# Bias rows doubled into the result buffers, and a slab ring of nineteen places instead of seventeen

## The diff under test

The buffer `row` is gone. The kv and q biases are doubled into `kv_q`, where the two results stand later; the other three, with the two head-norm gains, into `sides`, which also holds `lru_g`, `sg_lru` and `sg_attn`. `add_bias` reads the bias from its destination and writes the sum over it. Each of the seven steps (one load, six copies) is now two DMAs. The third buffer for squares gets a home of its own. The ring has 19 places; since 12 of them stay set aside for the last twelve query slabs, the row places for gathers go from 39 to 41.

```diff
-RING = 17
+RING = 19
...
-        row = sb("row", [P, N_ROW])
...
-        kv = sb("kv", [P, 2 * KV], F32, mid)
         heads = ExitStack()
-        q = sb("q", [P, HALF], F32, heads)
+        kv_q = sb("kv_q", [P, 2 * HALF], F32, heads)
...
+        kv, q = kv_q[:, 0:HALF], kv_q[:, HALF:2 * HALF]
...
-        sb("after_heads", [P, 4 * HALF], F32, mid)
+        sb("after_heads", [P, 5 * HALF], F32, mid)
...
-        lru_g = sb("lru_g", [P, HALF], F32, mid)
-        merged_t = lru_g[:].rearrange("p (k t) -> p k t", k=KB)
-        sg_lru = sb("sg_lru", [P, HALF], F32, mid)
-        sg_attn = sb("sg_attn", [P, HALF], F32, mid)
-        square_home = [hn, h1, sg_attn]
+        sides = sb("sides", [P, N_ROW - 2 * HALF], F32, mid)
+        lru_g, sg_lru, sg_attn = (sides[:, HALF * n:HALF * (n + 1)] for n in range(3))
+        merged_t = lru_g.rearrange("p (k t) -> p k t", k=KB)
+        third_square = sb("third_square", [P, HALF], F32, mid)
+        square_home = [hn, h1, third_square]
...
-            pool.dma_start(row[0::HALF_P, :], rows[0::HALF_P, :]).then_inc(row_loaded, 16)
+            pool.dma_start(kv_q[0::HALF_P, :], rows[0::HALF_P, 0:2 * HALF]).then_inc(row_loaded, 16)
+            pool.dma_start(sides[0::HALF_P, :], rows[0::HALF_P, 2 * HALF:]).then_inc(row_loaded, 16)
             for n, step in enumerate(ROW_STEPS):
 
-                pool.wait_ge(row_loaded, 16 * (n + 1))
-                pool.dma_start(row[step // 2::step, :], row[0::step, :]).then_inc(row_loaded, 16)
+                pool.wait_ge(row_loaded, 32 * (n + 1))
+                for home in (kv_q, sides):
+                    pool.dma_start(home[step // 2::step, :], home[0::step, :]).then_inc(row_loaded, 16)
...
-                v.scalar_tensor_tensor(out=dst, in0=bank[BANK[name]][:], scalar=factor, in1=rowof(name),
+                v.scalar_tensor_tensor(out=dst, in0=bank[BANK[name]][:], scalar=factor, in1=dst,
                                        op0=ALU.mult, op1=ALU.add).then_inc(sum_read, 1)
```

More of the change, by code:

```diff
@@ L216, in build @@
         heads.close()
+        kv, q = kv_q[:, 0:HALF], kv_q[:, HALF:2 * HALF]
         pairing = ExitStack()
+        sb("beside_pairs", [P, 2 * HALF], F32, pairing)
         pairs = sb("pairs", [P, P + T], F32, pairing)
@@ L220, in build @@
         turned = ExitStack()
+        sb("kv_kept", [P, HALF], F32, turned)
         p_t = sb("p_t", [P, SCORES, P], F32, turned)
@@ L268, in cols, with gain_of @@
             return vec[:, VEC[name]:VEC[name] + n]
-        def rowof(name, n=512, at=0):
-            return row[:, ROW[name] + at:ROW[name] + at + n]
+        def gain_of(name):
+            return sides[:, ROW[name] - 2 * HALF:ROW[name] - 2 * HALF + HEAD_DIM]
         def matof(name, n):
@@ L556, in _ @@
             act.wait_ge(sum_read, READ["lru_g"])
-            a(lru_g[:], lru_g[:], ACT.Gelu_apprx_tanh).then_inc(gated_f, 1)
+            a(lru_g, lru_g, ACT.Gelu_apprx_tanh).then_inc(gated_f, 1)
             first_tap(5)
@@ L576, in _ @@
             act.wait_ge(sum_read, READ["g_lru"])
-            a(sg_lru[:], sg_lru[:], ACT.Tanh, scale=0.5).then_inc(gated_f, 1)
+            a(sg_lru, sg_lru, ACT.Tanh, scale=0.5).then_inc(gated_f, 1)
             for n in range(3, 6):
@@ L585, in _ @@
             act.wait_ge(sum_read, READ["g_attn"])
-            a(sg_attn[:], sg_attn[:], ACT.Tanh, scale=0.5).then_inc(gated_f, 1)
+            a(sg_attn, sg_attn, ACT.Tanh, scale=0.5).then_inc(gated_f, 1)
             act.wait_ge(bias_turned, 1)
@@ L801, in head_norm @@
                     op0=ALU.mult, op1=ALU.mult))
-                chain(v.tensor_tensor(x3, x3, rowof(gain, HEAD_DIM).unsqueeze(1)
+                chain(v.tensor_tensor(x3, x3, gain_of(gain).unsqueeze(1)
                                       .to_broadcast([P, heads, HEAD_DIM]), ALU.mult))
@@ L823, in attention_heads @@
                 dve.sem_inc(head_ready, 1)
-                q3 = head_norm(q[:], 8, 1, "g_q", "rope_q", HEAD_DIM ** -0.5)
+                q3 = head_norm(q, 8, 1, "g_q", "rope_q", HEAD_DIM ** -0.5)
                 do(v.tensor_tensor(q3[:, :, low], rope_tmp[:, 0, :, :], rope_tmp[:, 1, :, :], ALU.subtract))
@@ L879, in _ @@
             gate_product(1)
-            dve.wait_ge(row_loaded, 16 * (len(ROW_STEPS) + 1))
-            add_bias("kv", kv[:], of_near)
+            dve.wait_ge(row_loaded, 32 * (len(ROW_STEPS) + 1))
+            add_bias("kv", kv, of_near)
             dve.wait_ge(sum_read, READ["kv"])
@@ L885, in _ @@
             do(v.memset(stats[:, 0, N_KV:], 1.0))
-            add_bias("q", q[:], of_own)
+            add_bias("q", q, of_own)
             dve.wait_ge(sum_read, READ["q"])
             step.wait()
-            head_squares(q[:], 8, 1)
+            head_squares(q, 8, 1)
             raw(3)
@@ L903, in _ @@
                 square(n)
-            add_bias("lru_g", lru_g[:], of_own)
+            add_bias("lru_g", lru_g, of_own)
             raw(5)
@@ L922, in _ @@
             square(4)
-            add_bias("g_lru", sg_lru[:], of_own)
+            add_bias("g_lru", sg_lru, of_own)
             square(5)
@@ L931, in _ @@
             gate_product(7)
-            add_bias("g_attn", sg_attn[:], of_own)
+            add_bias("g_attn", sg_attn, of_own)
             scan(5)
@@ L942, in _ @@
             dve.wait_ge(slab_used, DONE["o_attn"])
-            v.scalar_tensor_tensor(out=sg_attn[:], in0=sg_attn[:], scalar=1.0, in1=bank[BANK["o_attn"]][:],
+            v.scalar_tensor_tensor(out=sg_attn, in0=sg_attn, scalar=1.0, in1=bank[BANK["o_attn"]][:],
                                    op0=ALU.add, op1=ALU.mult).then_inc(sum_read, 1)
```

## The program it belongs to

```python
proj = xn @ w_in[l] + b_in[l]
lru_x, lru_g, q, k, v, g_lru, g_attn = jnp.split(proj, IN_OFFSETS, axis=-1)
y_lru = rglru_branch(lru_x, lru_g, ...)
...
merged = (jax.nn.sigmoid(g_lru) * (y_lru @ w_o_lru[l])
          + jax.nn.sigmoid(g_attn) * (y_attn @ w_o_attn[l]))
h = h + merged @ w_out[l]
hn = rmsnorm(h, norm_ffn_g[l])
h = h + peer_ffn(hn, peer_w_q[l], peer_b_q[l], peer_sub_keys[l], peer_u[l], peer_v[l])
# in peer_ffn, for each block of tokens:
u = jnp.take(u_emb, eb, axis=0)
act = jax.nn.gelu(jnp.einsum('td,thkd->thk', xb, u).astype(jnp.float32))
vsel = jnp.take(v_emb, eb, axis=0)
return jnp.einsum('thk,thkd->td', (gb * act).astype(vsel.dtype), vsel)
```

## Baseline

| | before |
|---|---|
| time, median of 3 runs | 371.69 us (369.6 to 372.97) |
| profiled execution, its time | 372.57 us |
| span of its slowest core | 370.7 us (cores 365.7 to 370.7) |
| TensorE busy | 240.4 us (65%) |
| VectorE busy | 224.8 us (61%) |
| ScalarE busy | 107.0 us (29%) |
| GpSimd busy | 144.4 us (39%) |
| moved by DMA | 117.20 MB, mean 316 GB/s |
| chain that ended last | DMA 40%, PE 30%, issue 12%, POOL 9% |

### One profiled run, no edit

How to read it: one execution, slowest core, us unless ns; L and a number is a source line. 1 busy time by engine, 2 the same in 40 slices (tenths; PEclk the granted TensorE clock), 3 DMA queues, 4 the chain that set the end, 5 groups by cost and what they waited for, 6 DMA issues and landing times.

```text
span 370.7 us, 3669 instructions; the slowest of 8 cores (365.7 to 370.7 us)
## 1 busy us (share of the span) xinstructions
PE 240.4 (65%) x1246; PEld 111.1 (30%) x1246; DVE 224.8 (61%) x516; ACT 107.0 (29%) x170; POOL 144.4 (39%) x139
## 2 busy tenths in 40 slices
PE   7799999999999799942614613605507209219096
PEld 2475555565633457830101101101001001002031
DVE  2777597959899525777664068573099570460740
ACT  2723589596689313441100001100001100000000
POOL 1001000000000000687576576676476675675840
PEclk9799999999999899985975865955957857757769
DMA  7999999998999999999999999999999999999993
GB/s 164 350 322 355 369 381 327 339 305 272 281 332 324 339 338 320 324 316 330 333 313 313 331 314 337 309 325 321 323 293 324 328 335 322 312 315 321 322 339 125
DMA packets 32148, 117.20 MB, mean 316 GB/s; under 512 B 3704, under 2 KB 3962, under 8 KB 31872
## 3 DMA queue, kind: packets, MB, share of 16 engines
q0 software_dynamic: 18720, 68.49, 56.7%
q1 hardware_dynamic: 13408, 48.46, 39.6%
HBM read 115.33 MB, written 0.26 MB: 312 GB/s over the span
## 4 chain that ended last, share of the span: by engine, by line
DMA 40%; PE 30%; issue 12%; POOL 9%; ACT 4%; DVE 2%; POOLq 0%; SPq 0%; DVEq 0%; ACTq 0%
DMA ring<-v_emb,expert 11%; DMA rows_early<-v_emb,expert 10%; PE bank L1188 7%; DMA rows_in<-u_emb,expert 7%; PE bank L1210 6%; POOL rows_in L451 5%; DMA rows_in<-v_emb,expert 4%; DMA rows_rout<-u_emb,expert 3%; PE bank L1164 3%; PE bank L1326 3%; DMA ib<-x_t 3%; DMA ring<-u_emb,expert 2%; PE bank L1199 2%; PE bank L1223 2%; POOL ring L451 2%
## 5 line engine op out<-in xcount | busy, mean ns | idle before, releaser
L451 POOL DMA_INDIRECT rows_in<-u_emb,expert x21 | 21.0, 999 | 115.7 <-DVE expert L1019 106.9
L1430 PE MATMUL bank<-ring,w_sel 128*64 128x512 f32 x100 | 32.4, 775 | 46.5 <-DVE w_sel L1121 26.0
L1107 DVE CUSTOM_DVE_ANT_0 ring<-ring,x_wide 128x1024 f32<-128x1024 f32 x26 | 31.9, 1226 | 45.3 <-DMA ring<-u_emb,expert 44.6
L622 ACT ACTIVATE acts<-dots 128x8 f32<-128x8 f32 x8 | 1.7, 210 | 157.3 <-DVEq L1110 157.3
L1430 PE MATMUL bank<-rows_early,w_sel 128*64 128x512 f32 x64 | 19.9, 719 | 33.8 <-DVE w_sel L1121 28.7
L1430 PE MATMUL bank<-rows_in,w_sel 128*64 128x512 f32 x76 | 21.7, 700 | 28.8 <-DMA rows_in<-v_emb,expert 17.6
L1107 DVE CUSTOM_DVE_ANT_0 rows_in<-rows_in,x_wide 128x1024 f32<-128x1024 f32 x21 | 25.7, 1225 | 14.4 <-DMA rows_in<-u_emb,expert 14.3
L451 POOL DMA_INDIRECT ring<-u_emb,expert x26 | 24.4, 938 | 23.2 <-issue 8.7
L451 POOL DMA_INDIRECT ring<-v_emb,expert x25 | 29.2, 1166 | 9.1 <-issue 7.9
L1210 PE MATMUL bank<-ring,xg_near 128*64 128x512 f32 x128 | 29.2, 599 | 0.0
L1430 PEld LDWEIGHTS bank<-ring,w_sel 128*64 128x64 f32 x100 | 7.1, 166 | 70.9 <-DVE w_sel L1121 42.1
(11 more groups left out here) (268 smaller groups left out, 477.4 us busy)
## 6 DMA issues: line engine op xcount, KB each, us to landing
ring<-slabs SPq DMA_DIRECT2D x75, 512.0 KB, 15.8
rows_early<-slabs SPq DMA_DIRECT2D x8, 512.0 KB, 10.7
ib<-x_t SPq DMA_DIRECT2D x2, 768.0 KB, 9.8
keys<-sub_keys SPq DMA_DIRECT2D x1, 1024.0 KB, 11.0
row<-row POOLq DMA_DIRECT2D x1, 672.0 KB, 7.6
ib<-x_t SPq DMA_DIRECT2D x1, 512.0 KB, 12.3
gw<-gates_w SPq DMA_DIRECT2D x1, 512.0 KB, 17.3
rows_wide<-slabs SPq DMA_DIRECT2D x1, 512.0 KB, 7.7
```

The source lines that it names most:

```text
L451: pool.indirect_dma_start(rows_of(i), None, (u_emb, v_emb)[table], bass.IndirectOffsetOnAxis(expert[:, r, GROUPS * h2 + g:GROUPS * h2 + g ...
L1107: v.tensor_tensor_reduce(slot, slot, x_wide[:], 1.0, 0.0, ALU.mult, ALU.add, dots[:, batch % 2, g:g + 1]).then_inc(dot_done, 1)
L1430: last = mm(bank[OUT_BANK][OWN * h:OWN * (h + 1), :], w_sel[:, batch % 2, g, :], rows_of(i)[:, HALF * h:HALF * (h + 1)], start=(batch == 0 ...
```

## On the chip

The kernel now needs 1.8% more time.

| | before | after |
|---|---|---|
| time, median of 6 runs each | 371.95 us (369.6 to 376.13) | 378.69 us (376.48 to 385.86) |
| ratio after/before | | 1.0183, 95% interval 1.0111 to 1.0255 |
| profiled execution, its time | 372.57 us | 376.55 us |
| span of its slowest core | 370.7 us | 374.8 us |
| TensorE busy | 240.4 us (65%) | 240.5 us (64%) |

The change made the kernel about 6.8 us slower (0.0183 x 371.95 us). The engines do the same work and the DMAs move the same bytes, so most of the time went into waiting.

The account below looks back on a forecast made before the run. TensorE was taken to set the pace from 20 to 84 us, full DMA engines after 121 us; 0 to 1 us gained, against a VectorE stall, summed to -1 to +0.5 us: 371.3 us, range 368.8 to 374.0.

Parts of the forecast that it names:

- The rows come about 4 us late: Doubling of the bias rows: seven more DMAs, 0.55 us more issue in each of seven steps, rows about 4 us later.
- VectorE stalls some 2 us: At VectorE's first read of the bias rows (51.61 us before): it waits some 2 us for the later rows.
- In a stretch where TensorE does not yet need what comes next from it: During VectorE's stall of some 2 us at the bias rows, TensorE was claimed not yet to need VectorE's next results.
- After 121 us a fixed amount of bytes goes through full DMA engines: After 121 us: sixteen slabs and all gathers, bytes unchanged, move at a DMA share of 0.98 to 0.99 until the tail.
- The ring and the two more row places bring 0 to 1 us: Slab transfers and gathers: slack only near 90 us, about 1 us of transfer; more places gain 0 to 1 us.
- the waits for the last LRU tile and for the scan inputs: Eight o_lru slabs wait until 103.01 us, query slabs until 121.53 us; arithmetic sets both, so transfer slack can't reach the end.
- The side claim: Sixteen issues after 121 us, taking 18.00 us: two more places may put the last some 2 us earlier, into a full queue.
- The way to slower: Bias-row doubling: each step 2 us longer, rows 14 us late, TensorE lacks split weights, some 6 us lost, 377 us; over 1% slower 0.08.

## Review

### Why the prediction was wrong

The main cause of the outcome is that the bias rows arrive about 4 us later. With each of the seven steps of their doubling made two DMAs, and nothing else changed, the kernel before went to 378.65 us, 1.45% slower (interval 1.18 to 1.73%). With one DMA a step and all the rest of the change kept, it took 373.65 us, a ratio of 0.9998 (0.9967 to 1.0028). With the rows late, VectorE was late with the softmax, and TensorE waited for it: 1.2 to 3.0 us on seven of the eight cores, where one core waited 1.3 us before. The forecast was 371.3 us and no change; measured were 378.69 us and a ratio of 1.0183.

**The rows come about 4 us late: right.** The prediction took 0.55 us for each of seven second issues. In the traces the interval from step to step went from 6.87 us ((42.49 - 1.28) / 6, first to last copy) to 7.46 us ((46.60 - 0.54 - 1.27) / 6, likewise between first issues), 0.6 us a step. With the second issue of the last step that makes 4.1 us, and VectorE's first use of the rows, the sum of the kv product and its bias (the kv sum), moved from 50.51 to 54.68 us on the mean of the eight cores.

**"VectorE stalls some 2 us": too small.** This term was read from one core, the slowest, whose VectorE reached the rows at 51.61 us with work right up to then, while the last copy had landed at about 50.0 us (42.41 + 7.6). That core had 1.6 us of room. On the mean of eight cores VectorE's wait grew from 0.96 to 5.44 us, 4.5 us. Five of the eight cores already waited for the rows before the change (0.45 to 3.10 us), so there was hardly any room to use up.

**"In a stretch where TensorE does not yet need what comes next from it": this is the step that failed.** The prediction put this stall at no more than 0.5 us in its sum, without naming what TensorE takes next from VectorE, apart from the split weights. Three things were overlooked. First and largest, VectorE takes its work in a fixed order: of the 4.2 us by which the kv sum was late, 3.6 us were left at the last step of the softmax 40 us later (92.53 to 96.13 us on the mean of eight cores). TensorE started the transposes of that result 3.2 us later than before (94.19 to 97.41 us). Second, the granted clock fell behind such a wait on some cores. On core 0 it was at 0.72 from 98 to 104 us where it had been at 1.00, and the stretch from those transposes to the product with v took 8.1 us in place of 6.5 us. On the mean of the cores that adds 0.6 us. Third, the projection `lru_g` goes into the PSUM bank that held the kv product, so it can't start before the kv sum has read that bank. This wait is real (2.87 us on core 0; four of the eight cores show one) but small in effect: it fell on the four cores whose TensorE was ahead of the other four, and TensorE was only 1.0 us late at the transposes of k that follow (69.53 to 70.50 us). With the doubling steps split and nothing else changed, the wait for the bank was 0.51 us and that for the softmax 2.99 us on core 3. A TensorE that is busy for 64 of 64 us says that it does not wait now; it says nothing of how far it is from waiting.

**After 121 us a fixed amount of bytes goes through full DMA engines: right, but read in one direction only.** The prediction used this to say that nothing gained ahead of that point reaches the end. The engines are full there (a share of 1.00 and 0.98 in the windows of the changed kernel). It also means that whatever moves that start moves the end: scan inputs 3.8 us later and first gather 4.2 us later on the mean of eight cores, slowest span 4.1 us longer (370.7 to 374.8 us).

**The ring and the two more row places bring 0 to 1 us: right as far as the runs can tell.** With one DMA a step and nineteen places, the dip of the DMA share near 90 us was filled (0.97 on core 0 where it had been 0.76), with a time ratio of 0.9998. Its interval, 1.2 us faster to 1.0 us slower, holds a gain of 1 us as well as none. That the waits for the last LRU tile and for the scan inputs stop such a gain is the prediction's argument; no run changed them. The side claim that the last query slab leaves 2 us sooner after its gate was not borne out: from first to last of the sixteen issues it took 17.51 us before and 17.45 us after, on the mean of eight cores.

**The way to slower was near in direction and wrong in kind.** It wanted each step 2 us longer and 14 us in all before anything reached the end. 0.6 us a step was enough, and the wait was for the softmax and a PSUM bank, not for split weights. That its 377 us lies near the measured 378.69 us is luck.

What is not settled is the exact size. The whole change measured 1.0183 (1.0111 to 1.0255), the steps split in two and nothing else changed 1.0145 (1.0118 to 1.0173), the changed kernel with 17 places 1.0131 (1.0088 to 1.0173). The intervals overlap, so one cause can account for all three. Their losses (6.8, 5.4 and 4.9 us by the ratios) are 0.7 to 2.6 us above the 4.2 us by which the first gather was late on the mean core. It is not that the metric picks the slowest of eight cores: over the executions that the ratios count, the mean span of the eight cores rose from 369.00 us to 373.85 us with the steps split alone and to 374.08 us with 17 places (four executions each), about as much as the time did. What adds the rest behind the first gather was not tested.

### What to carry to other kernels

A chain of small DMAs, each waiting for the one before, costs by its number of steps; before one more issue is put into each step, look at every core for who waits at its end, not at the slowest core alone. Slack is the time until the first consumer waits, followed through the fixed order of the engine in between (here to the softmax, 40 us on) and through buffers that are handed back (a PSUM bank here). A wait of TensorE can cost more than its length, when the granted clock falls behind it. Where two regions are filled in the same pattern, placing them side by side keeps one DMA a step and gives up none of the saved space.

### What the runs showed of the hardware

The steps of the doubling take almost the same time whatever they move. In the kernel before, copies of 21, 42, 84, 168, 336 and 672 KB landed 6.6, 6.5, 7.1, 6.9, 6.2 and 7.6 us after issue, while the DMA engines were at a share of 0.99 to 1.03. A copy of 32 times the bytes took 1 us more.

The Trainium skill, page "DMA: Bandwidth & Descriptors", section "Anatomy of one DMA — SWDGE (gpsimd) path", gives a DMA issued from GpSimd a fixed part of about 2.0 us plus its bytes at 436 GB/s. By that, an estimate for these copies would be 2.1 us for the smallest and 3.6 us for the largest; the trace has 6.6 and 7.6 us, and the measurement decides: in this kernel, beside slab traffic that fills the engines, the smallest copy took some three times as long. That the size of such a copy counts little, the trace bears out. The same page's section "Rules for kernel authors" advises to join many small transfers into one. Here one copy a step against two was worth 1.3 to 1.8%, though not through bytes or bandwidth, only through the issue of 0.54 us repeated in a serial chain.

Behind a wait of TensorE the granted clock can fall. In the three slower kernels (the changed one, the same with 17 places, and the kernel before with only the steps split) thirteen cores waited 2.99 to 3.03 us for the softmax. On nine of them the clock then fell for a few us (0.72 over 6 us on core 0 of the changed kernel is, as an estimate, 3.4 us at 0.50), and the stretch from the softmax transposes to the product with v took 7.9 to 9.4 us; on the other four it stayed at 1.00 and the stretch took 6.5 us. On every core with a shorter wait or none, in all six kernels, it took 6.5 us.
